# Loading six of the first routed expert's eight weight pieces as soon as the routing table is known

**Profile.** One profiled execution on the slowest core, in us unless ns is written; L12 is line 12 of the kernel. 1 busy time (PEld: TensorE's weight loads), 2 busy tenths in 40 slices (PEclk: granted clock), 3 DMA queues, 4 the chain that ended last, 5 costly groups with the idle time before them and its releaser, 6 DMA issues. The chain is left out here.

```text
span 2010.4 us, 26591 instructions
## 1 busy us (share of the span) xinstructions
PE 1710.8 (85%) x10002; PEld 997.6 (50%) x10003; DVE 837.6 (42%) x1210; ACT 427.9 (21%) x756; POOL 273.5 (14%) x320
## 2 busy tenths in 40 slices
PE   3779999999998989989996748939877939998895
PEld 0258888888876445557885722313222303332232
DVE  5077767622995069973325331202111202222225
ACT  0261123322343156652121300000000000000001
POOL 0000012310052000000002121202111202221120
PEclk8889999999998979999997558969988969999997
DMA  9957778832224220005203549989999998999956
GB/s 403 416 215 311 306 311 343 324 132 84 105 84 174 94 88 1 1 8 211 95 22 147 229 176 400 396 321 397 396 400 396 398 372 327 396 386 399 398 205 251
DMA packets 149133, 508.52 MB, mean 253 GB/s; under 512 B 11920, under 2 KB 11936, under 8 KB 114896
## 3 DMA queue, kind: packets, MB, share of 16 engines
q1 hardware_dynamic: 134096, 448.34, 57.5%
q10 hardware_dynamic: 5088, 35.71, 4.7%
q0 software_dynamic: 9888, 23.64, 3.2%
HBM read 485.07 MB, written 31.74 MB: 257 GB/s over the span
## 5 line engine op out<-in xcount | busy, mean ns | idle before, releaser
L887 PE MATMUL banks<-arena 128*32 128x512 f32 x3072 | 377.7, 641 | 129.7 <-DMA arena<-in_w_up 127.8
L887 PEld LDWEIGHTS banks<-arena 128*32 128x32 f32 x3072 | 99.0, 115 | 363.9 <-issue 361.0
L639 PE MATMUL banks<-lat_high,in_high 128*128 128x512 f32 x576 | 230.1, 399 | 20.2 <-DVE in_low L1211 10.3
L640 PE MATMUL banks<-lat_low,in_high 128*128 128x512 f32 x576 | 227.1, 394 | 0.0
L644 PE MATMUL banks<-lat_high,in_low 128*128 128x512 f32 x576 | 226.9, 394 | 0.0
L1557 DVE COPY arena<-banks 128x512 f32<-128x512 f32 x48 | 33.3, 693 | 451.3 <-PE banks L887 451.3
L908 PE MATMUL banks<-arena 128*32 128x512 f32 x1568 | 179.3, 597 | 2.2 <-DMA arena<-in_w_down 1.1
L1211 DVE TENSOR_TENSOR in_low<-arena,in_high 128x2048 fp32r<-128x2048 f32 x36 | 83.4, 2316 | 176.8 <-ACT in_high L985 176.7
L1239 DVE SCALAR_TENSOR_TENSOR arena<-arena 128x2048 f32<-128x2048 f32 x60 | 141.8, 2364 | 5.4 <-DMA arena<-in_w_mod 3.4
L639 PEld LDWEIGHTS banks<-lat_high,in_high 128*128 128x128 f32 x576 | 109.5, 190 | 41.6 <-DVE in_low L1211 11.8
L644 PEld LDWEIGHTS banks<-lat_high,in_low 128*128 128x128 f32 x576 | 109.1, 189 | 24.0
(11 more groups left out here) (296 smaller groups left out, 2220.3 us busy)
## 6 DMA issues: line engine op xcount, KB each, us to landing
arena<-in_w_mod SPq DMA_DIRECT2D x96, 1024.0 KB, 8.1
arena<-in_w_down SPq DMA_DIRECT2D x88, 1024.0 KB, 14.0
arena<-in_w_gate SPq DMA_DIRECT2D x88, 1024.0 KB
arena<-in_w_up SPq DMA_DIRECT2D x88, 1024.0 KB
arena<-in_w_in ACTq DMA_DIRECT2D x34, 1024.0 KB, 4.8
arena<-in_w_out SPq DMA_DIRECT2D x16, 1024.0 KB, 5.3
arena<-expert_rows SPq DMA_DIRECT2D x16, 512.0 KB, 10.5
arena<-in_x SPq DMA_DIRECT2D x4, 1024.0 KB, 10.2
```

Of the source, the lines that this page charges most:

```text
L639: nc.tensor.matmul(bank[u][:, :], hi, xh, start=first, stop=False)
L640: nc.tensor.matmul(bank[u][:, :], hi, xl, start=False, stop=False)
L887: mm = nc.tensor.matmul(bank[2][i * B:(i + 1) * B, :], xgT[:, k, :], WGU[s][:, c, n, kk * DE:(kk + 1) * DE], start=(k < 2), stop=(k >= KD ...
```

**Starting point.**

| what | value |
|---|---|
| time, median of three runs | 2013.08 us (2011.56 to 2014.21) |
| profiled execution, own time | 2012.27 us |
| its span | 2010.4 us |
| TensorE busy | 1710.8 us (85%) |
| VectorE busy | 837.6 us (42%) |
| weight transfers, gate / up / down | 88 each, 1 MB each |
| HBM read | 485.07 MB |

**Reference program.**

```python
N_EXPERTS, TOP_K, D_MODEL, D_EXPERT = 32, 2, 2048, 512

p_g = softmax((h @ w_rg) + b_rg)                 # group of 8 experts
wg, gidx = top_k(p_g, 1)
we, eidx = top_k(softmax(logit_in), TOP_K)       # two experts within it
...
def expert_block(args):                          # tokens of one expert
    xblk, e = args
    return (silu(xblk @ w_gate[e]) * (xblk @ w_up[e])) @ w_down[e]
```

**Modification.**

`load_expert` gets a list of pieces to load first and a second list before which the sync engine waits for the gather indices. For the first routed expert (number 1 in load order) the list is 0, 1, 4, 5, 6, 7, issued once the table is ready and the row and residual stores are out; pieces 2 and 3, whose place in the slot is routing's scratch memory, follow the indices. The loop over the other experts starts at 2.

```diff
-            def load_expert(j):
+            def load_expert(j, chunks=range(8), then=()):
...
-                for c in range(8):
+                for c in (*chunks, *then):
+                    if then and c == then[0]:
+                        sp.wait_ge(gidx_ready, 1)
                     sp.wait_ge(w_used[c], need + 1)
                     sp.sem_inc(step, 1)
                     sp.wait_ge(w_full[c], j * (32 if c < 4 else 16))
...
             sp.wait_ge(table_ready, 1)
-            n_load = sp.value_load(tab[0:1, 0:1], min_val=2, max_val=NE + 1)
+            n_load = sp.value_load(tab[0:1, 0:1], min_val=3, max_val=NE + 1)
             sp.wait_ge(rows_out, 16 * TS)
             sp.wait_ge(x1_out, 16 * TS)
-            sp.wait_ge(gidx_ready, 1)
-            with sp.Fori(1, n_load) as j:
+            load_expert(1, (0, 1, 4, 5, 6, 7), (2, 3))
+            with sp.Fori(2, n_load) as j:
                 load_expert(j)
```

**After the run.** Run time stayed within half a per cent, up by 0.38%.

| | before | after |
|---|---|---|
| time, median of 20 runs | 2012.17 us (2006.88 to 2021.83) | 2020.64 us (2014.26 to 2023.89) |
| ratio after / before | | 1.0038, 95% interval 1.0028 to 1.0048 |
| profiled execution, own time | 2012.27 us | 2020.92 us |
| its span | 2010.4 us | 2019.1 us |
| TensorE busy | 1710.8 us | 1711.9 us |

The account below looks back on a forecast made before the run. From 1203 us the weight stream was taken to bound the kernel, at 398 GB/s. Lost stream 2.3 us, restart 2.5 us and slot writes perhaps 0.4 us made the end 5.2 us later; predicted 2018.3 us, between 2012.5 and 2022.5 us.

Parts of the forecast that it names:

- only two pieces would go early: Sync queue: only pieces 0 and 1 (4.2 MB, 10.5 us) go early; it then stands at piece 4 until about 1203 us.
- Lost bytes and the restart: Weight stream, 1187 to 1203 us: 12.8 us of old stream against 10.5 us early, 2.3 us lost; restart from empty 2.5 us.
- Slot writes sharing the engines with the early pieces: Slot-table writes before the gather indices: sharing the DMA engines with the early pieces adds perhaps 0.4 us.
- The way to the other side: Down pieces' semaphores met at 1166 us: all 8.4 MB go early, stream ends about 20 us sooner, at 1993 us.
- a part may be absorbed where TensorE is last: Where TensorE, not the weight stream, is last, part of the delay may be absorbed; no size given.

**Why the kernel is slower, and where the prediction held.**

**The main cause, shown.** Pieces 4 to 7, the down projection's weights, wait on semaphores that TensorE counts up in its first pass through the down projection, and that pass runs behind the first block's gate/up product, which needs the gather indices. With those pieces moved ahead of 2 and 3 (the second half of gate and up) in an in-order queue, the queue stood 34.2 us where it had stood 1.3 us, and the DMA engines ran at 17 GB/s for 24 us. Only two of the six pieces went early. With TensorE's empty first down pass moved ahead of the first gather and what it waits for counted up before the slot table is read back, those semaphores are met at the table. The same six pieces then go early in the same order, and the kernel is 0.40% faster than the kernel before (ratio 0.9960, 0.9942 to 0.9977) instead of 0.38% slower. The moved pass alone, in the kernel before, doesn't make it faster (1.0012, 1.0000 to 1.0024). The loss is that of the weight stream: 166 us after the first write of the slot table the changed kernel had moved 2.7 MB less than the kernel before, 6.7 us at 398 GB/s. In five of the six other kernels built for the experiments this difference lies within the interval of the measured time; the one apart is the kernel before with only the pass moved, 0.4 us ahead and measured 2.4 us slower. The Trainium skill, "DMA: Bandwidth & Descriptors", section "Anatomy of one DMA — SWDGE (gpsimd) path", says that DMA engines do not wait on semaphores, the wait being on the issuing sequencer ahead of dispatch; the trace agrees, as pieces 2 and 3, whose own waits had been met, were issued only from 1211.46 us, behind the down pieces at 1208.12 us.

**That only two pieces would go early: held.** The prediction read it from the chain of waits of the kernel before, where the down pass at 1201.76 us is followed by the first down piece at 1203.17 us. In the changed kernel the queue waited on exactly that pass.

**Lost bytes and the restart, 4.8 us: held together, the restart too large.** The prediction summed 2.3 us of stream that is no longer moved and 2.5 us to start from empty. The changed order with nothing early was 4.2 us slower (ratio 1.0021, 1.0008 to 1.0034). In the changed kernel the stream was 5.3 us behind when the queue went on (122 against 179 GB/s over the 37.02 us since the first slot write) and 6.7 us behind 129 us later, so the restart cost about 1.4 us and not 2.5, an estimate from one profile each. The prediction counted bytes and not which piece is last. TensorE's second gate/up product needs pieces 2 and 3, which now land last, and it ended 18.5 us later than before (1236.2 against 1217.7 us in the profiles), 2.1 us of which lie ahead of the change. With 2 and 3 put ahead of the down pieces after the same long wait, that product ended 10 us sooner, and the kernel was still 4.6 us above before (ratio 1.0023, 1.0009 to 1.0037). So most of this wait is no loss at the end, and whether it is any isn't shown.

**Slot writes sharing the engines with the early pieces, "perhaps 0.4 us": the term that missed.** It was about 2.8 us. The eight small writes landed in 6.0 us instead of 2.1 us, so the indices, the first gather and the first gate/up product came 2.8 us later. And because the down pass that frees the queue stands behind that product, the delay went into the stream whole. Without early pieces the same order loses 4.2 us, which leaves about 3 for them. With 2.8 in place of 0.4 the sum is 7.6 us, the figure measured; that it fits so closely is luck, as the restart in it is about 1 us too large and the measurement reaches from 5.6 to 9.7 us. The forecast of 5.2 us was nearer than its terms were, since the two errors have opposite signs. The Trainium skill, "DMA: Bandwidth & Descriptors", section "Queues, rings and completion order", says that each DMA engine takes turns between its queues a packet at a time; that a small write then takes longer beside a bulk stream is what the 6.0 us show.

**The way to the other side: real, but over-priced.** The prediction gave 20 us of gain, should the down semaphores be met when the table is known. Built that way, the kernel gained 8.1 us. The step that fails is that the stream can run on as far ahead as the early pieces put it. When the first piece of expert 2 was issued, 39 us after the first slot write, the stream was 5.6 MB ahead, 14.0 us at 398 GB/s; 166 us after that write it was 8.3 us ahead. In between, the queue waited 44.9 us for TensorE to release slots, against 6.1 us before (1205 to 1335 us): with two slots, TensorE becomes the limit. It also began its first product 12.8 us later, as the slot writes landed in 6.3 us, their readback in 5.9 instead of 1.8 us, and the first gather shared the engines with pieces 2 and 3. The prediction did say that a part may be absorbed where TensorE is last, but gave it no price.

**What doesn't explain it.** The slot writes' sharing alone: the order with nothing early was still slower. A late first block as such: with only pieces 0 and 1 early and 2, 3 right at the indices, the first product started 6.9 us later than before, and no change in time was seen (ratio 1.0001, 0.9986 to 1.0017), as the early bytes and the later release of the down pieces cancelled out: the stream was level with that of the kernel before after 166 us (349 GB/s both).

**Open.** Whether it costs anything at the end that pieces 2 and 3 come last. The kernel before with only the empty down pass moved measured 1.0012 (1.0000 to 1.0024), although its trace reaches TensorE's wait near 1832 us 2.9 us sooner after the first slot write; where that went isn't known.

**What to carry to other kernels.**

Before moving a transfer ahead in an in-order queue, list every wait in front of it and every transfer behind it, and look at what counts those semaphores up, and when: a wait that shows 1.3 us in the profile because others stand in front of it can be 34 us once it is first. Release such a wait at its source (here an empty pass that nothing needs) before filling the hole. And price what the filled hole does to the small transfers in it, as they can be the chain to the next stage. Last, ask what holds the transfers behind the early ones: here two slots let only a part of the head start through.

**What the runs showed of the hardware.**

- Eight indirect writes of 128 four-byte entries each took a median of 2.1 us to land on idle DMA engines and 6.0 us beside a stream of 317 GB/s (the stretch's mean); the readback of the table (four transfers of 12.5 KB) took 1.8 us, and 5.9 us while the stream went on. The first gather took 2.2 us alone and 6.2 us beside two pieces.
- After the hole of 24 us the stream came back within a few us: 66 GB/s over 1208 to 1210 us, 362 GB/s over 1208 to 1222 us with that start in it, and 393 GB/s over 1208 to 1335 us, against 398 GB/s before.
- TensorE's first gate/up product, the same 64 matmuls, took 9.98 us in the changed kernel at a mean granted clock of 0.70, and 8.54 us at 0.82 in the one with pieces 2 and 3 put ahead of the down pieces, although in both TensorE had been idle for 25.8 us shortly before; what makes the difference isn't known. Where the moved down pass had ended 2.5 us ahead of it, it took 7.07 us at 1.00.
